# HGRN norm by Ln and Exp ahead of the last sample updates, turns between them, and a third token tile on two column groups

## What was changed

The third token tile (64 rows) of every token-major projection is computed in two column groups of TensorE, 256 of the 512 columns each, which land in rows 0 to 63 and 64 to 127 of the bank; VectorE copies or rotates them in two parts. `out_sums` (the sums of squares) stands ahead of the sample updates, with the fourth head's sums in free columns of banks 4 and 5. ScalarE computes the norm's factor as Exp(-0.5 Ln(mean + eps)) in place of Sqrt and VectorE's reciprocal. The transposes of q and k stand between the updates of one head and the next. The fourth adaLN turn stands behind `outputs(2)`. GpSimd loads the pages of the first two sample units ahead of the state store. The diff:

```diff
@@ -61,6 +61,7 @@
 N_F, N_Q, N_I, N_G, N_QKV, N_TURN, N_MAIN = 0, 4, 8, 11, 15, 24, 30
 KEYS = (2, 0, 1)
 OUT_BANK = (6, 0, 1, 2)
+HEAD_3 = ((4, 0, 192), (5, 192, 320))
 
 
 UNITS = HEADS + 4
@@ -237,7 +238,7 @@
         AL = carve(12032, LEVELS, 2, HG, 64)
         tot = [carve(14080, HG, NCHUNK), carve(14240, HG, 16), carve(14304, HG, 8), carve(14336, HG, 4), carve(14352, HG, 2)]
         S_END = carve(0, NSEQ, HG, P)
-        ktok = tmp[:, :, :].rearrange("p m t -> p (m t)")[:, 0:1536].rearrange("p (t n) -> p t n", t=TT)
+        ktok = [tmp[:, :, :].rearrange("p m t -> p (m t)")[:, at:at + 512] for at in (512, 1024, 0)]
         S_MID = tmp[:, :, :].rearrange("p m t -> p (m t)")[:, 1536:2048].rearrange("p (h n) -> p h n", h=HG)
         vx = [carve(22592, NS_SEQ, P), carve(12032, NS_SEQ, P)]
 
@@ -368,19 +369,21 @@
 
             pool.wait_ge(sem("keys_ps"), TT)
             pool.dma_start(S_END[:, 1:NSEQ, :, :], I["s0"]).then_inc(sem("s0_in"), 16)
-            pool.wait_ge(sem("upd_ev"), 2)
-            pool.wait_ge(sem("supd_ev"), 2 * HG)
-            pool.dma_start(O["hgrn"], S_END).then_inc(sem("hgrn_stored"), 16)
             pool.wait_ge(sem("hgrn_done"), 1)
             pool.wait_ge(sem("pages_in"), 16)
             for s in range(4):
+                if s == 1:
+                    pool.wait_ge(sem("supd_ps"), 2 * HG)
                 if s == 2:
-                    pool.wait_ge(sem("hgrn_stored"), 16)
+                    pool.wait_ge(sem("upd_ev"), 2)
+                    pool.wait_ge(sem("supd_ev"), 2 * HG)
+                    pool.dma_start(O["hgrn"], S_END).then_inc(sem("hgrn_stored"), 16)
                     for n, (name, src) in enumerate((("k", ktk), ("v", vtok))):
                         pool.wait_ge(sem("main_ev"), N_QKV + 6 + 3 * n - N_Q)
                         pool.dma_start(O[name][0:256, :].rearrange("(t p) n -> p t n", p=P), src[:, 0:2, :])\
                             .then_inc(sem("kv_stored"), 16)
                         pool.dma_start(O[name][256:T, :], src[0:64, 2, :]).then_inc(sem("kv_stored"), 16)
+                    pool.wait_ge(sem("hgrn_stored"), 16)
                 if s == 3:
                     pool.wait_ge(sem("turned_ev"), N_MAIN - N_TURN)
                     pool.wait_ge(sem("kv_stored"), 64)
@@ -531,16 +534,19 @@
                 e.activation(sqo[:, :, P * t:P * t + rows],
                              ps[4 + t][:, 0:HG * rows].rearrange("p (h n) -> p h n", h=HG), ACT.Square)\
                     .then_inc(sem("osq_ready"), 1)
+            e.wait_ge(sem("osum_ps"), 1)
+            sums = [(sqo[:, 0:3, :], banks[:, 4:7, 0:T])] + [(sqo[:, 3, lo:hi], ps[b][:, T:T + hi - lo]) for b, lo, hi in HEAD_3]
+            for dst, src in sums:
+                e.activation(dst, src, ACT.Ln, bias=const[:, K_EPS:K_EPS + 1], scale=1.0 / P).then_inc(sem("oln_ready"), 1)
+            e.wait_ge(sem("oln_ready"), len(sums))
+            e.activation(sqo, sqo, ACT.Exp, scale=-0.5).then_inc(sem("orstd_ready"), 1)
             for n in range(N_TURN, N_MAIN):
                 w, t = (n - N_TURN) // 3, n % 3
                 rows = TROWS[t]
                 e.wait_ge(sem("main_ps"), n + 1)
                 e.copy(qkT[:, w, :, P * t:P * t + rows], ps[n % 2][:, :].rearrange("p (a n) -> p a n", a=4)[:, :, 0:rows])\
                     .then_inc(sem("turned_ev"), 1)
-            for h in range(HG):
-                e.wait_ge(sem("osum_ps"), h + 1)
-                e.activation(sqo[:, h, :], ps[4 + h][:, 0:T], ACT.Sqrt, bias=const[:, K_EPS:K_EPS + 1], scale=1.0 / P)\
-                    .then_inc(sem("orms_ready"), 1)
+
             def spread_out(s):
 
                 e.wait_ge(sem("spv_used"), s + 1)
@@ -691,10 +697,17 @@
 
                 if t == 0:
                     piece(at)
-                rows = TROWS[t]
-                group(main_bank(n)[0:rows, :], [(uT[:, k, P * t:P * t + rows], w8[SLOT[at]][:, k, :]) for k in range(DT)])\
-                    .then_inc(sem("main_ps"), 1)
-                if t == 2:
+                bank = main_bank(n)
+                if t < 2:
+                    group(bank, [(uT[:, k, P * t:P * t + P], w8[SLOT[at]][:, k, :]) for k in range(DT)])\
+                        .then_inc(sem("main_ps"), 1)
+                else:
+                    for k in range(DT):
+                        for x in range(2):
+                            c = slice(256 * x, 256 * x + 256)
+                            ins = mm(bank[64 * x:64 * x + 64, c], uT[:, k, 2 * P:T], w8[SLOT[at]][:, k, c],
+                                     start=(k == 0), stop=(k == DT - 1))
+                            give(ins, "main_ps" if k == DT - 1 and x == 1 else None)
                     used(at)
 
             def ada_product(g, j):
@@ -780,7 +793,7 @@
 
                 pe.wait_ge(sem("keys_ev"), TT)
                 for h in range(HG):
-                    last = mm(ps[(7, 3)[t]][:, P * h:P * h + P], ktok[:, t, P * h:P * h + P], vt[:, t, P * h:P * h + P],
+                    last = mm(ps[(7, 3)[t]][:, P * h:P * h + P], ktok[t][:, P * h:P * h + P], vt[:, t, P * h:P * h + P],
                               start=True, stop=True)
                 last.then_inc(sem("upd_ps"), 1)
 
@@ -817,9 +830,11 @@
                     n = 2 * h + i
                     if n < 2:
                         pe.wait_ge(sem("upd_ev"), n + 1)
+                        if n == 1:
+                            pe.wait_ge(sem("ada_ev"), 4)
                     else:
                         pe.wait_ge(sem("supd_ev"), n - 1)
-                    mm(ps[(7, 3)[i]][:, :], ktok[0:NS_TOK, 2, P * h:P * h + P],
+                    mm(ps[(7, 3)[i]][:, :], ktok[2][0:NS_TOK, P * h:P * h + P],
                        vx[h % 2][0:NS_TOK, 4 * i:4 * i + 4, :].rearrange("p b n -> p (b n)"), start=True, stop=True)\
                         .then_inc(sem("supd_ps"), 1)
 
@@ -827,9 +842,19 @@
 
                 pe.wait_ge(sem("osq_ready"), TT)
                 pe.wait_ge(sem("o_ev"), TT)
-                pe.wait_ge(sem("supd_ev"), 2 * HG)
-                for h in range(HG):
-                    mm(ps[4 + h][:, 0:T], ones[:, :], sqo[:, h, :], start=True, stop=True).then_inc(sem("osum_ps"), 1)
+                for h in range(3):
+                    mm(ps[4 + h][:, 0:T], ones[:, :], sqo[:, h, :], start=True, stop=True)
+                for b, lo, hi in HEAD_3:
+                    last = mm(ps[b][:, T:T + hi - lo], ones[:, :], sqo[:, 3, lo:hi], start=True, stop=True)
+                last.then_inc(sem("osum_ps"), 1)
+
+            def turn_tokens(n):
+
+                src, t = (qtok, ktk)[(n - N_TURN) // 3], n % 3
+                rows, bank = TROWS[t], main_bank(n)
+                for p in range(PAIRS):
+                    last = pe.transpose(bank[:, P * p:P * p + rows], src[0:rows, t, P * p:P * p + P], ident[0:rows, 0:rows])
+                last.then_inc(sem("main_ps"), 1)
 
             beside = iter([(g, j) for g in range(1, 6) for j in range(4)])
 
@@ -869,26 +894,22 @@
                 elif i == 7:
                     outputs(1)
                     outputs(2)
+                    pe.wait_ge(sem("upd_ev"), 2)
+                    ada_turn(3)
                 else:
+                    out_sums()
                     for h in range(HG):
                         updates_sample(h)
+                        if h < 3:
+                            turn_tokens(N_TURN + 2 * h)
+                            turn_tokens(N_TURN + 2 * h + 1)
                 if i < 6:
                     ada_beside(1)
-            for i, src in enumerate((qtok, ktk)):
-                for t, rows in enumerate(TROWS):
-                    n = N_TURN + 3 * i + t
-                    bank = main_bank(n)
-                    for p in range(PAIRS):
-                        last = pe.transpose(bank[:, P * p:P * p + rows], src[0:rows, t, P * p:P * p + P],
-                                            ident[0:rows, 0:rows])
-                    last.then_inc(sem("main_ps"), 1)
-            pe.wait_ge(sem("supd_ev"), 2 * HG)
-            ada_turn(3)
-            out_sums()
             qT, kTn = qkT[:, 0, :, :], qkT[:, 1, :, :]
             pe.wait_ge(sem("turned_ev"), N_MAIN - N_TURN)
-            pe.wait_ge(sem("orms_ready"), HG)
-            pe.wait_ge(sem("ada_ev"), 4)
+            pe.wait_ge(sem("oln_ready"), 1 + len(HEAD_3))
+            pe.wait_ge(sem("supd_ev"), 2 * HG)
+
             def prompt_scores(h):
 
                 p, e, o = h // 2, 64 * (h % 2), ps[h % 2]
@@ -1703,24 +1724,33 @@
                 else:
                     stt(dst[:, h, :], dst[:, h, :], w, src, MUL, MUL).then_inc(sem("main_ev"), 1)
 
+            def last_tile():
+
+                return [(slice(64 * x, 64 * x + 64), slice(256 * x, 256 * x + 256)) for x in range(2)]
+
             def straight(n, dst, t):
+
+                v.wait_ge(sem("main_ps"), n + 1)
+                if t < 2:
+                    cp(dst[:, t, :], ps[n % 2]).then_inc(sem("main_ev"), 1)
+                else:
```

(50 more changed lines are left out.)

## What the kernel has to compute

```python
q_a, k_a, v_a, q_b, f_b, i_b, g_b = jnp.split(u @ w_in, EVEN_SPLITS, axis=-1)
q_a, k_a = _rope(q_a, pos), _rope(k_a, pos)
o_a = _moba(q_a, k_all, v_all, pos0)         # softmax attention; samples also read 2 cached pages each
# HGRN2: gated linear recurrence, state 128 x 128 per head and sequence
o, s_last = _gated_linear_recurrence(qf, kf, vf, log_f, s0)
o = o * lax.rsqrt(jnp.mean(o * o, axis=-1, keepdims=True) + NORM_EPS) * norm_w
o = o * jax.nn.silu(g)
out = jnp.concatenate([o_a, o_b], axis=-1) @ w_out
```

## Where the time went without the edit

| | before |
|---|---|
| median of 3 runs | 1250.13 us (1248.77 to 1253.49) |
| profiled execution: own time, span | 1252.65 us, 1251.0 us |
| busy over the span | PE 89%, PEld 51%, DVE 34%, ACT 12%, POOL 2% |
| 100 to 150 and 150 to 200 us: PE busy, granted clock, DMA share | 50.00 of 50 us in both, 1.00 in both, 0.69 and 0.73 |
| 250 to 300 us | PE 43.39 of 50 us, clock 0.70, DMA share 0.33 |
| 295 to 305, ..., 345 to 355 us | DMA share 1.00 to 1.02, 399 to 424 GB/s; PE 8.06, 9.70, 8.11, 6.69, 6.93 and 0.00 of 10 us |
| 365 to 395 us | DMA share 0.00 to 0.01 |
| store of the HGRN states | 2304 KB, 7.2 us from issue to landing, issued at 277.36 |
| stores of k and v | issued at 308 to 310 us, 31.4 to 36.4 us to landing |

### One profiled run, no edit

The page is one execution under the profiler, slowest core; times in us unless marked ns, Lnnn a source line. Parts: engine busy times, 40 slices in busy tenths (PEclk is TensorE's granted clock), DMA queues, the critical chain, the costliest instruction groups (busy, mean ns, idle before and its releaser), DMA issues.

```text
span 1251.0 us, 12748 instructions
## 1 busy us (share of the span) xinstructions
PE 1112.9 (89%) x5416; PEld 641.4 (51%) x5416; DVE 420.8 (34%) x972; ACT 154.5 (12%) x287; POOL 23.9 (2%) x48
## 2 busy tenths in 40 slices
PE   4889999998759859999999997998868999999995
PEld 1555644753425656555444445776566444444453
DVE  0431133146412431222222238646441222222236
ACT  1200000013211111000000002062111000000001
POOL 0000000003010000000000000000000000000000
PEclk9889999868869859999999998998958999999998
DMA  9625766318941506999999970325504999999931
GB/s 385 277 95 207 287 244 243 163 48 335 419 190 53 217 2 246 416 389 383 380 384 382 382 314 22 134 83 191 202 1 181 414 391 384 381 381 385 381 127 42
DMA packets 38289, 317.08 MB, mean 253 GB/s; under 512 B 3122, under 2 KB 3522, under 8 KB 6610
## 3 DMA queue, kind: packets, MB, share of 16 engines
q1 hardware_dynamic: 33504, 297.80, 59.1%
q0 software_dynamic: 3424, 14.44, 2.9%
q10 hardware_dynamic: 1298, 3.95, 0.8%
HBM read 311.05 MB, written 5.13 MB: 253 GB/s over the span
## 4 chain that ended last, share of the span: by engine, by line
PE 81%; DVE 7%; DMA 5%; issue 2%; ACT 2%; POOL 1%; POOLq 0%; DVEq 0%; ACTq 0%
PE banks L638 25%; PE banks L1145 18%; PE banks L1184 9%; PE banks L1128 8%; PE banks L1231 7%; DMA scr<-in_v 3%; DMA cols<-in_cols 2%; PE banks L647 2%; PE banks L708 2%; PE banks L739 1%; PE banks L1159 1%; PE banks L808 1%; PE banks L1207 1%; PE banks L953 1%; ACT scr L462 1%
## 5 line engine op out<-in xcount | busy, mean ns | idle before, releaser
L638 PE MATMUL banks<-uT,ring 128*128 128x320 f32 x448 | 127.9, 446 | 12.1 <-DVE scr L1702 4.8
L1128 PE MATMUL banks<-scr 128*128 128x128 f32 (+1 forms) x864 | 108.2, 285 | 14.3 <-DVE scr L1500 14.3
L638 PEld LDWEIGHTS banks<-uT,ring 128*128 128x128 f32 x448 | 87.3, 196 | 53.1 <-issue 14.9
L1145 PE MATMUL banks<-ring,scr 128*64 128x512 f32 x512 | 112.7, 592 | 1.5 <-ACT scr L462 1.5
L1184 PE MATMUL banks<-ring,scr 128*64 128x512 f32 x512 | 113.4, 595 | 0.0
L1128 PEld LDWEIGHTS banks<-scr 128*128 128x128 f32 x864 | 104.4, 200 | 16.2 <-DVE scr L1500 14.5
L1145 PE MATMUL banks<-scr 128*64 128x512 f32 x512 | 112.6, 592 | 0.0
L1231 PE MATMUL banks<-scr 128*128 128x320 f32 (+1 forms) x288 | 84.3, 449 | 12.9 <-ACT scr L462 11.6
L638 PE MATMUL banks<-ring,uT 128*128 128x512 f32 (+1 forms) x192 | 87.5, 610 | 0.0
L1145 PEld LDWEIGHTS banks<-ring,scr 128*64 128x64 f32 x512 | 37.5, 137 | 73.0 <-issue 73.0
L1145 PEld LDWEIGHTS banks<-scr 128*64 128x64 f32 x512 | 37.7, 137 | 72.2 <-issue 72.2
(11 more groups left out here) (302 smaller groups left out, 1011.3 us busy)
## 6 DMA issues: line engine op xcount, KB each, us to landing
ring<-in_ew SPq DMA_DIRECT2D x68, 2048.0 KB, 10.5
ring<-in_w SPq DMA_DIRECT2D x40, 2048.0 KB, 9.4
scr<-in_ew SPq DMA_DIRECT2D x34, 2048.0 KB, 15.0
scr<-in_v POOLq DMA_DIRECT2D x16, 256.0 KB, 11.3
scr<-in_kT POOLq DMA_DIRECT2D x14, 256.0 KB, 13.3
out_hgrn<-scr POOLq DMA_DIRECT2D x1, 2304.0 KB, 7.2
scr<-in_s POOLq DMA_DIRECT2D x1, 2048.0 KB, 10.7
hT<-in_xT ACTq DMA_DIRECT2D x1, 1280.0 KB, 16.2
```

The costliest lines, as they stand in the source:

```text
L638: last = mm(out, a, b, start=(first and i == 0), stop=(final and i == len(pairs) - 1))
L1128: ins = mm(ps[half][:, PAIR * (d % 4):PAIR * (d % 4) + w], utok[:, t, P * d:P * d + P], pick[:, t, :, :].rearrange("p e n -> p (e n)")[:, ...
L1145: ins = mm(ps[bank][SLOTS * x:SLOTS * x + SLOTS, :], xe[:, kk, SLOTS * x:SLOTS * x + SLOTS], wab[SLOT[n]][:, x, kk % 4, :], start=(kk == 0 ...
```

## Measured

Change in run time: -1.2%.

| | before | after |
|---|---|---|
| median | 1249.68 us of 4 runs (1248.77 to 1253.49) | 1234.8 us of 4 runs (1232.99 to 1236.94) |
| ratio, 95% interval | | 0.9878 [0.9855, 0.9901] |
| profiled execution: own time, span | 1252.65 us, 1251.0 us | 1236.94 us, 1235.3 us |
| first scores start at | 286.25 us | 270.86 us |
| scores of the third sample unit start at | 355.24 us | 343.59 us |

The account below looks back on a forecast made before the run. Bound first by TensorE (first projections), then by DMA, full at about 420 GB/s from 295 to 355 us. Sum: 1250 - 23 + 1 = 1228 us, range 1217 to 1240.

Parts of the forecast that it names:

- The third token tile on two column groups: Four token-major projections: tile falls from 7.01 to about 3.5 us; three tiles save 10.5 us, the fourth about 4.
- Interleaving updates, turns and sums: Between last projection and first scores: no longer one behind the other, no wait for the last sample update; saves about 6 us.
- The first scores would come about 19 us earlier: Start of attention's first scores, at 286.25 us before: about 19 us earlier; the following units 22 us.
- the 2 us that I took off: Token-major projections: 2 us deducted from the tile gain, as VectorE's level chain has less time to hide in.
- The norm's output, which releases the page loads: Ahead of the softmax chain and page loads: the norm's output comes over 30 us earlier.
- Pages loaded in idle time and the state store moved into the full stretch would about cancel: DMA: two sample units' page loads partly in idle time, against the 2.3 MB store (7.2 us alone) in the full stretch.
- the 23 us by which the third sample unit was to start sooner: Third sample unit: the 23 us taken off 1250 us in the forecast sum.
- my forecast of 332 us for that unit: Third sample unit, bound by its page loads: starts near 332 us instead of 355.24.
- the 22 us that it gave the units behind a shorter softmax chain: Attention units following the first scores: 22 us earlier.
- The reciprocals leave the head of the softmax chain: Head of the softmax chain: the four reciprocals, 8.19 us, and the product at 292.12 us leave it.
- the rival: Column groups don't overlap; state store, slowed by ring's loads, holds third unit's pages past 355 us: 1258 us; slower 0.02.
- What follows would move with the third unit: Everything behind the third sample unit moves with its start, giving 1228 us in all.

## Review

### Why the prediction was right in its direction and too large in its size

The forecast was 1228 us, 22 us less than before; measured were 1234.8 us, 14.9 us less (ratio 0.9878 [0.9855, 0.9901]).

The main cause of the gain is that TensorE reached the first attention scores 15.4 us earlier (270.9 us against 286.3). Attention works through 8 prompt units and then 4 sample units, and at the first scores a stretch starts whose length is set by transfers: adaLN weights, the samples' cached pages, stores, and two MoE weight pieces keep the DMA engines at a share of 0.97 to 1.00 until the pages of the third sample unit land. It starts earlier, but does not get shorter: 72.7 us after the change, 69.0 before. With 4 MB of MoE weights held out of it, the changed kernel took 1225.3 us and the kernel before 1238.3, about 10 and 11 us less, with the computation untouched.

Point by point:

- **The third token tile on two column groups would take about 3.5 us instead of 7.0.** Right: 3.60 us, and 5.55 instead of 9.31 for the last one, where the granted clock was lower. With this part alone the kernel took 1242.8 us, 0.9937 of before, or about 8 us less.
- **Interleaving updates, turns and sums would save about 6 us.** Right: from the end of the last third tile to the first scores it took 14.0 us, before 20.9; 0.95 us of that is an adaLN turn that now stands ahead of the tile.
- **The first scores would come about 19 us earlier.** Measured 15.4. Missing are some 3 us of tile gain: three tiles of 3.4 us should have brought TensorE forward by 10.2 us up to 223 us, less the 2 us that I took off; they brought 5.6. The 2 us for VectorE's level chain were not needed: TensorE's wait at it grew only from 1.95 to 2.28 us. Up to there the profiled run started its token tiles 1.0 us later (90.30 against 89.29), and had two short stretches at a reduced granted clock: one adaLN product took 3.17 us and one 2.92, each 1.85 before, and the tile behind it 7.64 instead of 7.06. In two other profiled runs with the same code up to here, those two stretches were at full clock, and TensorE came from its first token tile to the same point in 130.0 us instead of 133.2 (139.9 in the kernel before), which is the gain that the forecast had for the tiles without its deduction. In three others the short stretches were as slow as here, and a profile of the kernel before with only the MoE weights held back had two of its own (143.2 us instead of 139.9), so the old code is not free of them either. What brings them was not tried.
- **The norm's output, which releases the page loads, would come over 30 us earlier.** Measured 26.3: the product ended at 267.3 us against 293.6, nearly 4 us short of the forecast, as the first scores are too.
- **Pages loaded in idle time and the state store moved into the full stretch would about cancel.** This is the step that failed, and with it the 23 us by which the third sample unit was to start sooner. The first page load was issued at 268.8 us, 2.1 us ahead of the first scores, so nearly nothing fell into idle time: the DMA share was 0.00 from 250 to 270 us. The 2.3 MB store, which had run beside idle DMA engines, now took its share: 29.7 MB passed between first scores and third sample unit instead of 27.2, and the stretch grew by 3.7 us where my forecast of 332 us for that unit made it shrink by 4. Two terms that cancel would have left it at 69 us, which is 336 us with first scores 19 us earlier; the forecast gave the unit 23 us, about the 22 us that it gave the units behind a shorter softmax chain, though this unit waits for transfers. The unit started at 343.6 us: of the 11.6 us missing to 332, 3.6 are the later first scores and 7.9 the longer stretch. With 2 MB of the store left out, the kernel took 1228.4 us and the stretch 68.4 us.
- **The reciprocals leave the head of the softmax chain.** They did, and prompt units started sooner, the third by 20.6 us. But they were not on the path that set the end: with Sqrt and the four reciprocals (8.2 us) put back behind the last sample update, the kernel took 1237.7 us, 2 to 3 us more than with Ln and Exp. The prompt units that now ran ahead waited 7.0 us for adaLN weights.
- **The store would stand ahead of the third unit's pages; the rival had it hold them back until later than 355 us, for 1258 us in all.** It did stand there, 44.5 us from issue to landing, and the trace's chain names it. But its place in the queue was not the cause: put ahead of all pages, it landed in 12.0 us, and the third unit's scores started at 344.5 us instead of 343.6. What had made it cheap before was the idle time ahead of the first scores, and that is gone: issued first, it was still issued 0.5 us behind them, where before it was 8.9 us ahead. The Trainium skill, DMA: Bandwidth & Descriptors, section Issuing engines are not separate DMA queues, says that transfers started from several engines run on the same 16 DMA engines and interleave; this run agrees, as the third unit came at the same time in either order.
- **What follows would move with the third unit.** It gained 3.6 us more: from that unit's scores to the output projection's first half it took 37.9 us against 41.5, at a mean granted clock of 0.91 against 0.82 (windows of the kernel after and of the kernel before, with the granted clock third from the right):

```profile
343.59:381.48 37.89, 32.16 (x170) 15.88 (x170) 7.33 (x47) 5.24 (x14) 0.16 (x1) 0.91 0.08 31
...
355.24:396.69 41.45, 35.71 (x169) 17.08 (x170) 7.32 (x47) 5.23 (x14) 0.00 (x0) 0.82 0.09 35
```

In these profiles this made up for the longer stretch. It is the clock of single profiled executions and no gain of this change alone: the same stretch took 37.5 us with only the third tile changed and 40.7 us with the store issued first. The clock was low where TensorE had stood idle: behind a wait of 19.1 us the third sample unit's 16 score matmuls took 3.68 us at 0.50, the lower of the two levels (1.2 GHz), and behind one of 2.8 us, in the kernel before with the MoE weights held back, 1.95 us at 1.00 (2.4 GHz).

Left open: what of the 8 us between the third tile alone and the full change (1242.8 and 1234.8) is the interleaving and what the order of loads, since these were not run apart; the traces give 7.6 us to the earlier first scores and take 3.3 off for the longer stretch, which leaves 4.3. The two profiled executions are 3.5 us apart, as one was the fastest of its kernel and the other the slowest; so the single profiles cannot account for all of the 8 us between the medians. What moves the granted clock ahead of the first scores is open too.

### What to carry to other kernels

Ahead of a stretch with full DMA engines, count its bytes: here its length was bytes over 383 to 408 GB/s, and it got shorter only when bytes left it. Issuing transfers late can still lengthen it: with the page loads 12.6 us later it took 76.7 us instead of 72.7 for the same bytes. A gain of computation inside such a stretch (here the reciprocals) is not to be added to its end. Look for the transfers in it that nobody needs yet; here 4 MB of the next stage's weights cost 10 to 11 us in both kernels, about two thirds of the 14.9 us that this change saved. A store is free as long as it has idle DMA engines to run beside. When a change closes that idle time, the store costs its bytes in whatever order it is issued.

### What was not expected of the hardware

- Ln and then Exp took two table loads of 1.28 us here, one ahead of each. The Trainium skill, ScalarE: Activation LUTs, section Table sets: the hidden batching unit, has ln then exp in one set with one load; in this trace there are two, and the measurement decides. The second stands between the two operations (260.88 us) and delays the norm by its 1.28 us. The kernel before had two as well, one ahead of Sqrt (281.61 us) and one ahead of the first softmax's Exp (286.17 us).
- A 256 KB store took 34.1 us to land behind 4 MB of pages, against 44.5 us for the 2304 KB one in the same place. Time from issue to landing in a full queue says where a transfer stands, not what it costs: 2 MB less shortened the stretch by only 4.3 us.
- The same instructions ran up to 8 us apart in profiled runs ahead of the first scores (262.8 to 270.9 us), by granted clock. In the changed kernel's run, with TensorE busy throughout, the window from 130 to 142 us had 0.86:

```profile
130.00:142.00 12.00, 12.00 (x66) 7.46 (x65) 2.18 (x3) 0.44 (x1) 0.00 (x0) 0.86 0.59 194
```

and in the profile of the kernel that stored only the prompt's state it had full clock:

```profile
130.00:142.00 12.00, 12.00 (x79) 8.60 (x77) 2.71 (x4) 0.87 (x2) 0.00 (x0) 1.00 0.68 261
```

A difference below 5 us between two single profiles of this kernel therefore needs the timed rounds beside it.
